# w_out's recurrence pieces in a group behind block 11 and late in the attention, V's weights first, value matmuls in 64-column pairs, output banks by age, and another order table

### Which function is being tuned?

```python
z = einsum('btd,de->bte', x, w_in) + b_in            # D_MODEL 2048 -> q, k, v, attn gate, lru input, lru gate
q, k, v, g_attn, x_lru, g_lru = split(z, ...)        # 1024, 256, 256, 1024, 1024, 1024 columns
# attention: 16 query heads of 64, 4 key heads, chunks of 64, a chunk sees itself and 2 before it
s = einsum('bnqhgd,bnkhd->bnhgqk', q, k) * 64 ** -0.5 - slopes * dist
s = where(valid, s, NEG_INF); m = maximum(max(s), sink); e = exp(s - m)
o = einsum('bnhgqk,bnkhd->bnqhgd', e / (sum(e) + exp(sink - m)), v)
# recurrence: causal width-4 convolution, then RG-LRU with block-diagonal gates
xc = conv_b + sum(conv_in[:, j:j + T] * conv_w[j] for j in range(4))
log_a = -8 * sigmoid(xc @ w_ga + b_ga) * softplus(-lam); a = exp(log_a)
b = sqrt(max(-expm1(2 * log_a), 0)) * sigmoid(xc @ w_gx + b_gx) * xc
h = associative_scan(a, b)                           # h_t = a_t h_(t-1) + b_t
u = concat(o * silu(g_attn), h * silu(g_lru))
y = layer_norm(DEEPNORM_ALPHA * x + u @ w_out)       # also key, value, conv and state outputs
```

### What does the change do?

- WOB_AT: the recurrence pieces 6, 7, 4 and 0 are issued together behind the load of block 11; 1, 2, 3 and 5 behind those of blocks 24, 26, 28 and 30 (before: three behind block 11 and one each behind 13, 15, 17, 19 and 21).
- In the first half V's weights are loaded ahead of the recurrence gates' weights, the bias table waits until V's weights are in, and the small identity is loaded at the half's end.
- A prompt unit's values are made by the 64 columns of V of each of the two heads, into partitions 0 to 63 and 64 to 127 of the bank, where before each matmul used 128 columns, 64 of them zeros, and wrote all 128 partitions. The count of matmuls is the same.
- The first eight output banks are filled in the order in which their last step came in the order table.
- BLOCKS and both tables of HALVES are another order of the same steps.

```diff
--- before.py
+++ after.py
@@ -30,13 +30,13 @@
 NTILE = [8, 9]
 
 
-BLOCKS = ("x0 K0 g0 q0 q1 q3 q2 x1 V x2 g1 q7 K1 x3 q6 g2 x4 q4 q5 g3 x5 a5 g4 a4 a6 x6 g5 a7 a0 x7 g6 a3 a2 g7 a1"
+BLOCKS = ("x0 K0 g0 q0 q1 q3 q2 x1 V x2 q4 g1 q6 x3 q5 g2 K1 q7 x4 a6 g3 x5 g4 a4 a5 x6 g5 a3 a0 x7 g6 a1 a7 g7 a2"
           .split())
 WBLK = [b for b in BLOCKS if b != "V"]
 NBLK = len(WBLK)
 NFIRST = 4
 KHALF = 8
-WOB_AT = {(0, 12): (6, 7, 4), (0, 14): (0,), (0, 16): (1,), (0, 18): (2,), (0, 20): (3,), (0, 22): (5,)}
+WOB_AT = {(0, 12): (6, 7, 4, 0), (0, 25): (1,), (0, 27): (2,), (0, 29): (3,), (0, 31): (5,)}
 FIRST_BANKS = (0, 1, 2, 5, 3, 4, 6, 7)
 RING = (0, 1, 2, 5)
 RT = 3
@@ -45,17 +45,17 @@
 
 
 HALVES = ["""
-l - - l l ll - - - l lllll ll l lm - lSBEm l SB Em lSRNB RSEBN R lESNVB - SORlEll - l NBS lVEOmlRNlBm - lRNV - SEBlmO
...
+l l l - ll - - - l lllll l llllm - - - SBm ES Bl ERNSlB lSR NBE S EmRBNlSRlllBNEEmlRlN l R SmVBV N - OO - l SElB
...
 """.split(), """
...
 """.split()]
 
 
@@ -149,6 +149,7 @@
         ring, nip, nev, ngate, ngm, ngt, noa, nod, nun, nv, ng = 0, 0, 0, 0, 0, 0, 0, 0, 0, 0, 0
         self.gate_end, self.ip_end, self.un_end = [], [], []
         openb = None
+        self.first_out = []
 
         def take():
             nonlocal ring
@@ -161,8 +162,13 @@
             done = [0, 0]
             units = att_units(p)
             gated = set()
-            for st in STEPS[p]:
+            used = dict.fromkeys(range(8), 0)
+            for at, st in enumerate(STEPS[p]):
                 kind = st[0]
+                if kind == "S":
+                    used[3] = used[4] = at
+                elif kind == "V":
+                    used[6 + self.unit[(p, st[1])] % 2] = at
                 if kind == "ko":
                     for i in range(NFIRST):
                         for gi in range(2):
@@ -175,6 +181,7 @@
                     nip += 1
                     self.ip[(p,) + st[1:]] = nip
                 elif kind == "ipb":
+                    used[openb] = at
                     openb = None
                 elif kind == "rest":
                     self.bank[(p,) + st[1:]] = take()
@@ -202,6 +209,7 @@
                 elif kind == "L" and st[2] in (5, 6):
                     for gi in range(2):
                         self.bank[(p,) + st + (gi,)] = take()
+                        used[self.bank[(p,) + st + (gi,)]] = at
                         ngm += 1
                         ngt += 1
                         self.gm[(p,) + st + (gi,)] = ngm
@@ -209,6 +217,7 @@
                 elif kind == "L" and st[2] == 7:
                     if p == 1:
                         self.bank[(p,) + st] = take()
+                        used[self.bank[(p,) + st]] = at
                         ngm += 1
                         ngt += 2
                     self.gm[(p,) + st] = ngm
@@ -238,6 +247,7 @@
             self.gate_end.append(ngate)
             self.ip_end.append(nip)
             self.un_end.append(nun)
+            self.first_out.append(sorted(range(8), key=lambda b: used[b]))
         self.noa, self.nod = noa, nod
 
 
@@ -724,12 +734,14 @@
                                        lhsT=vt[0:nk, 2 * j + h, :], rhs=PTs[0:nk, u % RT, 4 * h + half:4 * h + half + 3:2, :],
                                        start=(q == 0), stop=(q == len(parts) - 1))
             else:
-                parts = [(0, (i + 1) // 2 - i % 2, h) for h in range(2)] + [(1, i // 2 + 1, h) for h in range(2)]
-                parts = parts[2:] if p == 0 and i < 2 else parts
-                for q, (half, t, h) in enumerate(parts):
-                    ins = e.matmul(PS[:, b, 0:256].rearrange("p (a q) -> p a q", a=2),
-                                   lhsT=V[:, t, j, 64 * h:64 * h + 128], rhs=PTs[:, u % RT, 4 * h + half:4 * h + half + 3:2, :],
-                                   start=(q == 0), stop=(q == len(parts) - 1))
+                parts = [(0, (i + 1) // 2 - i % 2), (1, i // 2 + 1)]
+                parts = parts[1:] if p == 0 and i < 2 else parts
+                for q, (half, t) in enumerate(parts):
+                    for h in range(2):
+                        ins = e.matmul(PS[64 * h:64 * h + 64, b, 0:256].rearrange("p (a q) -> p a q", a=2),
+                                       lhsT=V[:, t, j, 128 * h:128 * h + 64],
+                                       rhs=PTs[:, u % RT, 4 * h + half:4 * h + half + 3:2, :],
+                                       start=(q == 0), stop=(q == len(parts) - 1))
             pv_mm.on(ins)
             free[b] = oev_sig(p, n)
 
@@ -796,10 +808,9 @@
 
             e.wait_ge(lr_d.sem, NLD * (8 * p + 7))
             e.wait_ge(woB_in.sem, 16 * 8)
-            for t in range(2):
-                for cg in range(4):
-                    bank_wait(4 * t + cg)
-                    y_part(p, t, cg, list(range(8, 15)))
+            for b in PL.first_out[p]:
+                bank_wait(b)
+                y_part(p, b // 4, b % 4, list(range(8, 15)))
             e.wait_ge(lr_d.sem, NLD * 8 * (p + 1))
             for t in range(2):
                 for cg in range(4):
@@ -1335,12 +1346,13 @@
                 wload(1, 4)
                 for s, n in zip(y_out, STORES):
                     e.wait_ge(s.sem, 16 * n)
-            wg_in.on(e.dma_start(out=wg[:].rearrange("p a c e -> p (a c e)"), in_=wg_d), 16)
             if p == 0:
-                c_idb.on(e.dma_start(out=identb[:], in_=ident_d), 16)
+                wv_in.on(e.dma_start(out=wv[:].rearrange("p k n -> p (k n)"), in_=wv_d), 16)
+                wg_in.on(e.dma_start(out=wg[:].rearrange("p a c e -> p (a c e)"), in_=wg_d), 16)
             else:
+                wg_in.on(e.dma_start(out=wg[:].rearrange("p a c e -> p (a c e)"), in_=wg_d), 16)
                 wload(1, 5)
-            wv_in.on(e.dma_start(out=wv[:].rearrange("p k n -> p (k n)"), in_=wv_d), 16)
+                wv_in.on(e.dma_start(out=wv[:].rearrange("p k n -> p (k n)"), in_=wv_d), 16)
             if p == 1:
                 for s in range(2):
                     ck_in.on(e.dma_start(out=ckst[:, s, :], in_=ck[s]), 16)
@@ -1363,6 +1375,8 @@
                             woB_in.on(e.dma_start(out=woB[:, q, :], in_=woutb_d[:, q * 2048:(q + 1) * 2048]), 16)
             assert nxt == NBLK
             e.wait_ge(lr_d.sem, NLD * (8 * p + 7) + 1)
+            if p == 0:
+                c_idb.on(e.dma_start(out=identb[:], in_=ident_d), 16)
             for cg in range(4):
                 if cg == 1:
                     e.wait_ge(lr_d.sem, NLD * 8 * (p + 1))
@@ -1407,6 +1421,8 @@
             bv_in.on(e.dma_start(out=bv[:], in_=bv_d), 16)
             if p == 1:
                 idf_in.on(e.dma_start(out=identf[:], in_=ident_d), 16)
+            else:
+                e.wait_ge(wv_in.sem, 16)
             bias_in.on(e.dma_start(out=bias[:].rearrange("p u k -> p (u k)"), in_=bias_d), 16)
             if p == 1:
                 e.wait_ge(v_d.sem, PL.vn[(1, 8)])
```

More of the change, by code:

```diff
@@ L47 @@
 HALVES = ["""
-l - - l l ll - - - l lllll ll l lm - lSBEm l SB Em lSRNB RSEBN R lESNVB - SORlEll - l NBS lVEOmlRNlBm - lRNV - SEBlmO
[L49 to L52, removed]
-""".split(), """
[L54 to L58, removed]
+l l l - ll - - - l lllll l llllm - - - SBm ES Bl ERNSlB lSR NBE S EmRBNlSRlllBNEEmlRlN l R SmVBV N - OO - l SElB
+VOERVS l BNSlmERBOlNl - SVVREO BNSlROlBENRN - - - l VVSB OEE ORlml SNB lRNm - VEV lOO SBEmR Nl lS VlBVSO B -
+RElSlllNBRmlNEl - m SOlBVO - E - l RSBVVRlOlNm - ES l NBllSROVlNlmlmE RBENO - - - E lRRSVBNmNV - - lSBOOE - lR
+VSEBVRll SO ONBNEl SlBVVERl llOONElSRBRNlm Nm ER - - - lVVSON B - - l - OVSlmBEO l l lVSlOERlBmlN l - l - RmSVEm B Ol
+lR lNl lllNmV Om ERN - - - VmV O - O VVO O
+""".split(), """
+- - - - - l - l - ll - - - - l - l - - - l - - l l - - ll - - - m l - lll - ml - - - lSlBSBE SEBRN E RNSBlEm lSBl - -
+R llRl lNmEVlOlNVSBR - NEmRN - SV OB l OSlE BlSVEm B RNE OS lR NVBRllVESBO llNOlSRBN - - - EmlR VVmSENBOl O - l
+VRlESBRNlOEV S B SmN ORE lBNSB E SVllRBV RO NmllElNO lR - mE NVVSRl B l OE SOl BNSE RBmlVOVSRON ElBll RSlBlNlN - lmE
+ESRBVV O - NRmlNO - - EVVSBmO Rl lO SVEBlNO ERSVBNO ESB RS BlNElSVVRlOlBlRNm - NEl O - - l SVBEVORR - lN - - EmSN l
+lmOBlV lSEROVVll OBSlNlBl l Om ESmRRNl - VNB lOE lmRE - N l lRVVSBOOllNmmER - N VOV m O - - V VOO
 """.split()]
```

### What does the profiler show before the change?

One profiled execution on the slowest core, in us unless ns is written; L12 is line 12 of the kernel. 1 busy time (PEld: TensorE's weight loads), 2 busy tenths in 40 slices (PEclk: granted clock), 3 DMA queues, 4 the chain that ended last, 5 costly groups with the idle time before them and its releaser, 6 DMA issues.

```text
span 859.5 us, 15071 instructions; the slowest of 8 cores (846.0 to 859.5 us)
## 1 busy us (share of the span) xinstructions
PE 817.1 (95%) x4648; PEld 433.9 (50%) x4732; DVE 577.4 (67%) x1292; ACT 491.0 (57%) x1104; POOL 72.8 (8%) x141
## 2 busy tenths in 40 slices
PE   5998997899999999999999999999999998999995
PEld 2446443344444444444566765656556665444442
DVE  2127886788898841574740679897989997067565
ACT  0056897688879821122254379999899886022111
POOL 9010010000000010300020000000000000000000
PEclk9999999899999999999999999999999999999998
DMA  9999489688666489999697236756576666886413
GB/s 132 171 169 183 79 125 103 118 136 126 108 101 113 84 146 215 286 207 255 220 193 135 50 66 102 123 90 121 82 116 100 106 92 106 184 343 244 172 56 118
DMA packets 99206, 121.93 MB, mean 142 GB/s; under 512 B 75116, under 2 KB 77676, under 8 KB 93240
## 3 DMA queue, kind: packets, MB, share of 16 engines
q0 software_dynamic: 19728, 60.33, 45.0%
q1 hardware_dynamic: 79240, 60.38, 27.3%
q10 hardware_dynamic: 160, 0.26, 0.1%
HBM read 145.71 MB, written 18.14 MB: 191 GB/s over the span
## 4 chain that ended last, share of the span: by engine, by line
PE 77%; DMA 12%; issue 3%; DVE 3%; ACT 3%; POOL 2%; DVEq 0%; ACTq 0%; SPq 0%; POOLq 0%
PE p_PS L608 43%; PE p_PS L740 23%; DMA s_wv<-wv 6%; DMA s_PTs<-s_P 4%; PE p_PS L621 3%; PE p_PS L730 3%; DMA s_woA<-wouta 3%; PE p_PS L696 2%; PE p_PS L663 1%; POOL s_xT L1320 1%; PE p_PS L752 1%; POOL s_w L1323 1%; POOL s_wb L1327 0%; ACT s_Pe L940 0%; ACT s_gA L884 0%
## 5 line engine op out<-in xcount | busy, mean ns | idle before, releaser
L608 PE MATMUL p_PS<-s_xT,s_wb 128*128 128x512 bf16 (+2 forms) x2382 | 435.6, 337 | 5.0 <-issue 2.3
L608 PEld LDWEIGHTS p_PS<-s_xT,s_wb 128*128 128x128 bf16 x2432 | 234.7, 98 | 180.5 <-issue 8.2
L975 ACT ACTIVATE s_junk<-s_yy,s_lnst 128x2048 bf16<-128x2048 f32 (+1 forms) x17 | 33.2, 1952 | 198.9 <-DVE s_lnst L1304 198.9
L940 ACT ACTIVATE s_Pe<-s_ssc,s_negm 128x193 bf16<-128x193 f32 (+3 forms) x272 | 118.7, 445 | 16.9 <-DVE s_negm L1132 10.3
L740 PE MATMUL p_PS<-s_woB,s_uT 128*128 128x512 bf16 x504 | 119.5, 383 | 2.8 <-ACT s_gA L884 2.4
L740 PE MATMUL p_PS<-s_woA,s_uT 128*128 128x512 bf16 x499 | 117.7, 379 | 2.3 <-DMA s_woA<-wouta 1.6
L1282 DVE SCALAR_TENSOR_TENSOR s_yy<-s_yy,p_PS 128x512 f32<-128x512 f32 x66 | 43.2, 684 | 93.7 <-DMA s_yy<-xp 55.9
L740 PEld LDWEIGHTS p_PS<-s_woB,s_uT 128*128 128x128 bf16 x512 | 50.4, 99 | 63.3 <-issue 4.6
L740 PEld LDWEIGHTS p_PS<-s_woA,s_uT 128*128 128x128 bf16 x512 | 50.0, 98 | 62.2 <-issue 2.1
L1316 POOL DMA_DIRECT2D s_wb<-win x59 | 31.3, 531 | 562.0 <-PE p_PS L608 522.9
L1128 DVE TENSOR_TENSOR s_ssc<-p_PS,s_bias 128x384 f32<-128x384 f32 (+3 forms) x136 | 66.8, 533 | 8.7 <-PE p_PS L696 7.8
(11 more groups left out here) (151 smaller groups left out, 802.4 us busy)
## 6 DMA issues: line engine op xcount, KB each, us to landing
s_wb<-win POOLq DMA_DIRECT2D x59, 512.0 KB, 6.0
s_yy<-xp SPq DMA_DIRECT2D x16, 1024.0 KB, 11.1
yp<-s_yy SPq DMA_DIRECT2D x15, 1024.0 KB, 5.8
s_woA<-wouta POOLq DMA_DIRECT2D x8, 1024.0 KB, 12.8
s_xT<-xt POOLq DMA_DIRECT2D x16, 272.0 KB, 26.9
s_xT<-xt POOLq DMA_DIRECT2D x16, 256.0 KB, 19.9
s_woB<-woutb POOLq DMA_DIRECT2D x8, 512.0 KB, 12.7
s_wv<-wv POOLq DMA_DIRECT2D x2, 1024.0 KB, 31.3
```

The costliest lines, as they stand in the source:

```text
L608: ins = e.matmul(PS[:, b, 0:hi - lo], lhsT=wpart(p, i, k), rhs=xT[:, k, lo:hi], start=(k == 0), stop=(k == 15))
L940: ins = e.activation(out=Pe[:, u % 2, w, 0:nk + 1], in_=ssc[:, u % 2, w, ko_:ko_ + nk + 1], func=AF.Exp, bias=negm[:, u % 2, w:w + 1], acc ...
```

### How fast was the old version?

| | |
|---|---|
| median of 3 runs | 855.69 us |
| profiled execution, its own time | 860.57 us |
| span of its slowest core, of all cores | 859.5 us, 846.0 to 859.5 us |
| TensorE busy | 817.1 us (95%) |
| VectorE busy | 577.4 us (67%) |
| ScalarE busy | 491.0 us (57%) |
| GpSimd busy | 72.8 us (8%) |
| value matmuls of prompt units (128x128 weights, 256 columns) | 248, 38.2 us |
| mean granted clock of TensorE, by core | 0.989 to 0.995 |

### What was predicted before the run?

TensorE was taken to bound the kernel almost everywhere, 817.1 us busy of 859.5. Terms 2 + 8 + 4 = 14 us (V's weights, hole, pairs; bank order at most some tenths) gave 842 us, range 833 to 853 us.

### What happened to the run time?

New time over old: 1.039, so slower.

The changed kernel takes 889.42 us (median of 4 runs, 882.56 to 895.67) where the kernel before takes 856.02. The ratio is 1.039, with a 95% interval of 1.032 to 1.045: slower, and outside the predicted range on the far side. The chip runs some executions, of any kernel, with a whole die at a lower clock (0.85 to 0.89 in one of them); the ratios of this document leave those out, so they can differ a little from the quotient of the medians.

The account below looks back on a forecast made before the run.

Parts of the forecast that it names:

- The strongest way to the other side: Attention: too little lead for VectorE and ScalarE, late pieces delaying transposes; 7 us stalls per half, about 860 us; slower: 0.09.
- The hole between 120 and 200 us: TensorE 10.1 us idle plus 3.2 us from clock; four pieces moved behind block 11 should recover 8 of 13.3 us.
- 64-column pairs: Prompt units' four value matmuls: 0.60 us against a sample unit's 0.46, saving 0.14 us in 60 units, 8.4 us of TensorE.
- the count of 4 us for both: Pairs' 8.4 us counted as 4: VectorE nearly full, last recurrence chunk and w_out's loads setting the pace at a half's end.
- V's weights first: V's first matmul waits 2.1 us for its weights; loading them ahead of the gate weights should remove that.

### Why was the prediction wrong?

The prediction was 842 us, 14 us less than before; measured were 889.42 us.

**The main cause of the outcome, which the prediction did not have.** At the end of the first half the change brings three transfers within about half a microsecond: the identity (a small matrix, 32 KB in 256-byte packets), a DMA transpose of attention probabilities, and the first attention-row weights of the output projection (woA, 1 MB in 8192-byte packets). On the slowest core the DMA engines then moved 21 to 30 GB/s for 30 us, against 176 to 256 GB/s on a core that was spared; a transpose took 42.8 us instead of 4.5, and TensorE stood still. Four of the eight cores had a transpose of 34 us or more there, two one of 15 to 19, two were spared. Below I call this the choke. Every edit that took one of the conditions away removed it: with the identity loaded at the start the kernel took 846.8 us, with the identity 9 us earlier 849.9 us, with woA in 4096-byte packets 849.8 us, with woA held until the transposes had landed 856.7 us, with the old order table, in which the transposes have landed before the identity is issued, 856.5 us; the changed kernel, run again, took 886.4 us.

The step that failed is the cost of moving the identity's load to the half's end together with a new order of work: the prediction does not mention the identity, so it stands in its sum at nothing, and of the half's end it said only that the last recurrence chunk and the weights set the pace. What the runs showed in its place is some 40 us (886.4 to 889.4 us against 846.8). The prediction had read the transposes as the transfers that suffer beside other loads; every load that the diff moves should have been placed against them.

One thing about the identity is open. In both runs that moved it away, woA was issued 0.3 us ahead of the transpose, and in the changed kernel 0.2 us behind it. That order alone, without the identity's packets, was not tried at this place. Against it speaks the second half, where woA is issued 0.4 us behind a transpose in every profile of the changed kernel and the last two transposes took 5.4 to 7.6 us; that is another place with another spacing. That moving the identity causes and cures the loss is shown, the way in which it does so is not.

**"The strongest way to the other side is late pieces delaying transposes, 7 us in each half."** The victim was right, the main culprit wrong. The late pieces (recurrence-row weights of the output projection, loaded late in the attention) and the new order together do cost something: between 200 and 240 us TensorE idles 1.1 to 4.3 us on the cores of the changed kernel, where it idled 0.2 us at most before; on the worst of them 3.8 us go to a wait for VectorE, and 1.1 us on the slowest core to a transpose. With the old order of the work and the late pieces, three of eight cores had transposes of 17 to 21 us there and came some 6 to 10 us late to the output projection. With the new order and only the identity moved, the kernel still beat the one before, at a ratio of 0.986. The price of 7 us had no row behind it, and was far below the 43 us of one transpose.

**"The hole between 120 and 200 us gives 8 us."** The mechanism held: TensorE is busy 40.00 of 40 us in both stretches after the change, at full clock. The size was read from the slowest core. In the kernel before, the other seven cores idled only 1.1 to 2.9 us there where the slowest idled 10.1, so the step is worth its full price only in executions in which some core falls into the hole. And the hole looks like the choke in small, transposes that hang while few bytes move, which the prediction did not see. The slowest core of the kernel before:

```profile
138.00:142.00 4.00, 4.00 (x20) 1.79 (x19) 0.97 (x1) 3.91 (x11) 0.00 (x0) 1.00 0.57 23
146.00:150.00 4.00, 1.44 (x9) 0.90 (x10) 3.32 (x10) 1.03 (x5) 0.00 (x0) 0.77 2.00 56
```

and another core (7) in the same time:

```profile
138.00:142.00 4.00, 4.00 (x21) 1.81 (x19) 3.91 (x11) 3.93 (x10) 0.00 (x0) 1.00 1.02 177
146.00:150.00 4.00, 4.00 (x22) 1.70 (x21) 2.87 (x9) 3.21 (x12) 0.00 (x0) 1.00 1.15 190
```

The last two numbers are the DMA share and GB/s: 23 and 56 GB/s against 177 and 190. The slowest core's two transposes issued at 133.4 and 136.7 us took 13.1 and 21.4 us, on no other core was one of the first half above 12.1. No identity and no 8192-byte weights are near; the loads there are of 512 KB in 4096-byte packets. With the old order and the pieces late, the hole between 120 and 200 us is gone (0.0 to 2.1 us idle on all cores) and comes back behind 220 us on three: moving the pieces moves the place.

**"64-column pairs save 0.14 us a unit."** The size came out, but from unlike rows. The 0.60 us that the prediction took for a prompt unit is one that ran right behind a wait; most units in the chain of the kernel before took 0.44, less than the 0.46 of the sample unit that it was compared with. An undisturbed unit before (core 7), and two together and one alone after:

```profile
204.57 0.44 PE p_PS L730 x4
160.57 0.56 PE p_PS L741 x8
172.35 0.34 PE p_PS L741 x4
```

So a unit saves 0.16 us where two stand together and 0.10 alone. The Trainium skill, "TensorEngine Tiling (Array Packing)", section "When to Use Tiling", names a 2x column tiling for weights 64 columns wide; in time the trace gives 1.6 times at best. For the 32 prompt units of the second half that is 3.2 to 5.1 us. From the last output matmul of half one to the first of half two, 3.4 us arrived with the old order (median of the cores 304.8 us, before 308.2) and 0.8 us with the new one (307.4). In the first half no run tells the pairs from the other steps, so the count of 4 us for both is not confirmed.

**"V's weights first take away 2.1 us."** The wait is gone, and V's first matmul starts at 68.2 to 70.4 us instead of 69.7 to 71.6: about 1.3 us.

**The sum.** Without the choke the whole is of the forecast size: the changed kernel with the identity put back was 1.4% (0.4% to 2.4%) below the kernel before, some 12 us, where 14 were forecast. In the profiled executions the slowest core gained 13.7 us and the median core 7.4 (850.0 to 842.6), so part of the agreement hangs on a core being in the hole before, and it is partly luck that the terms, one of them from unlike rows, add up so near.

**What stays open.** Which edits remove the choke at the half's end is shown, its inside is not. On a struck core the trace has transpose packets of 0.58 us in place of 0.05 and packet times that overlap while next to nothing moves. The Trainium skill, "DMA: Bandwidth & Descriptors", section "Queues, rings and completion order", says that each DMA engine takes its queues in turn, a whole packet at a time, and gives such a packet as some 9 to 17 descriptors typically, which need not be what the profile counts as a packet. If each transpose packet of the profile waited behind one of woA's, it would wait some 0.59 us (0.796 x 16 x 20 / 429 on the spared core, an estimate), near the 0.58 us; but that does not explain that only 49 packets of woA's queue moved in 20 us. The choke is not bound to the identity or to 8192-byte packets either, as the smaller ones with transposes of 17 to 21 us show. Why some cores are spared is not settled: at the half's end all eight issue with the same spacing.

### What carries over to other kernels?

Before moving a load, even one of 32 KB, list what is issued within a microsecond of its new place, above all transposes and loads with long packets; a harmless place in the program can be a harmful moment on the DMA engines. The issue of a load also takes time (0.53 us for the identity here) and shifts what stands behind it in the queue, so an experiment that takes a load away should be read with the new issue times beside it. Read all cores: a spread of 38 us between cores that run one program says that the loss is an event and not work, and a spared core beside a struck one shows the event by difference. And size a gain by the median core as well as by the slowest, since a hole that only the slowest core has is a matter of chance too.

### What did the hardware show that was not expected?

- With identity, transpose and woA issued within 0.5 us: 26 GB/s over 20 us on the slowest core, at a DMA share above 1, and transposes of up to 46.6 us; with any one of the conditions taken away, at most 14.3 us at that place.
- A smaller choke without identity or 8192-byte packets: 23 GB/s over 4 us and a transpose of 21.4 us on one core of the kernel before, 21.1 us on one core with the old order and late pieces.
- Halving the packet of a load from 8192 to 4096 bytes, with twice the transfers and the same bytes, took the kernel from 1.035 to 0.990 of the time of the kernel before.
- Whether a core is struck changes from run to run with the same instructions: in the profiled execution cores 0 and 6 were spared (845.6 and 843.2 us), in another one cores 1, 2, 5 and 7 (840.7 to 844.5 us).
- Behind the idle stretch TensorE ran the first matmuls of the output projection at 0.50 of full clock (329 to 334 us on the slowest core), and at a mean of 0.92 in the next 5 us.
